# A third casting copy of weights per tile in the first pass, and copies from the first tile on in the second

## The edit

In the first pass GpSimd issues three casting copies per tile, after the stores of pairs 2, 5 and 8, in place of two, after those of pairs 2 and 7, and goes on until slab 59 has been copied (before: slab 51). The second pass issues three per tile as before, but from n = 1 on in place of n = 2, and from slab 60 on.

```diff
-CAST_A = 52
+CAST_A = 60
...
                 for p in range(11 if fed(n) else 0):
                     for t in fed(n):
                         store_h(t, p)
-                    if n >= 3 and p in (2, 7):
-                        cast_dram(min(NDIRECT + 2 * (n - 3) + p // 5 + 1, CAST_A))
+                    if n >= 3 and p in (2, 5, 8):
+                        cast_dram(min(NDIRECT + 3 * (n - 3) + p // 3 + 1, CAST_A))
...
                 if 1 <= n <= NT:
                     end_columns(n - 1, range(8))
                     edges(n - 1)
-                    if n >= 2:
-                        cast_dram(min(CAST_A + 3 * (n - 1), NSLAB))
+                    cast_dram(min(CAST_A + 3 * n, NSLAB))
```

## The program it belongs to

```python
for layer in range(2):
    h = rmsnorm(x, g[0])
    h = mixer_ab(h, ...) if layer == 0 else mixer_c(h, ...)   # gMLP + pooling, or gated short conv
    x = x + rmsnorm(h, g[1])
    h = swiglu(rmsnorm(x, g[2]), w_gate, w_up, w_down)        # 1024 -> 2816 -> 1024
    x = x + rmsnorm(h, g[3])
```

## Baseline

| | |
|---|---|
| median of three runs (lowest to highest) | 4293.76 us (4211.85 to 4447.56) |
| the profiled execution, its own time | 4148.73 us |
| its span on the slowest core (all cores) | 4147.2 us (4115.2 to 4147.2) |
| TensorE busy | 3939.4 us, 95% of the span |
| chain that ended last | PE 87%, DMA 5%, DVE 4% |
| DMA, mean over the span | 932.99 MB, 225 GB/s |
| queue of GpSimd's transfers | 154.17 MB, 13.4% of 16 engines' span |

### Profiler output for the unedited kernel

How to read it: one execution, slowest core, us unless ns; L and a number is a source line. 1 busy time by engine, 2 the same in 40 slices (tenths; PEclk the granted TensorE clock), 3 DMA queues, 4 the chain that set the end, 5 groups by cost and what they waited for, 6 DMA issues and landing times.

```text
span 4147.2 us, 66662 instructions; the slowest of 8 cores (4115.2 to 4147.2 us)
## 1 busy us (share of the span) xinstructions
PE 3939.4 (95%) x19878; PEld 1943.0 (47%) x19878; DVE 1926.4 (46%) x3880; ACT 1668.3 (40%) x3050; POOL 333.4 (8%) x786
## 2 busy tenths in 40 slices
PE   4679999999999999999999998899999999999998
PEld 2334444444545554444444444444444444454564
DVE  4555555555555524567666666662212222222222
ACT  4533555555555623344444444442221222222222
POOL 0000000001000110111111111110000000000000
PEclk8789999999999999999999999999999999999999
DMA  6468777777898895488888888786555565666774
GB/s 203 143 205 277 218 230 220 227 229 230 232 236 246 246 300 212 162 251 246 263 252 247 274 256 242 217 287 224 195 180 197 190 205 199 205 219 206 236 243 151
DMA packets 263260, 932.99 MB, mean 225 GB/s; under 512 B 28128, under 2 KB 64096, under 8 KB 258144
## 3 DMA queue, kind: packets, MB, share of 16 engines
q1 hardware_dynamic: 229200, 774.56, 58.6%
q0 software_dynamic: 33712, 154.17, 13.4%
HBM read 820.61 MB, written 170.93 MB: 239 GB/s over the span
## 4 chain that ended last, share of the span: by engine, by line
PE 87%; DMA 5%; DVE 4%; issue 2%; ACT 1%; SPq 0%; DVEq 0%; ACTq 0%; POOLq 0%
PE PS L616 42%; PE PS L583 28%; PE PS L539 10%; DMA RG<-wbf 2%; PE PS L523 2%; PE PS L504 2%; PE PS L494 2%; DMA X<-wsrc 1%; PE PS L459 1%; DMA wbf<-RG 1%; DMA X<-wbf 1%; DVE XG L1045 1%; DVE H L1147 0%; DVE CV L1246 0%; DVE CV L1241 0%
## 5 line engine op out<-in xcount | busy, mean ns | idle before, releaser
L616 PE MATMUL PS<-XG,RG 128*128 128x512 bf16 (+2 forms) x4752 | 981.7, 366 | 12.7 <-DVE RG L1293 9.8
L616 PEld LDWEIGHTS PS<-XG,RG 128*128 128x128 bf16 x4752 | 465.5, 98 | 506.5 <-issue 23.5
L583 PE MATMUL PS<-ARENA,RG 128*128 128x512 bf16 (+2 forms) x3080 | 652.9, 369 | 38.7 <-DMA RG<-wbf 28.8
L844 ACT ACTIVATE SQ<-PS 128x512 bf16<-128x512 f32 (+2 forms) x416 | 235.1, 565 | 695.1 <-PE PS L583 694.4
L1027 DVE TENSOR_TENSOR SQ<-SQ 128x512 bf16<-128x512 bf16 (+5 forms) x312 | 113.2, 363 | 844.2 <-ACT SQ L844 794.7
L583 PEld LDWEIGHTS PS<-ARENA,RG 128*128 128x128 bf16 x3080 | 305.0, 99 | 367.1 <-issue 61.9
L539 PE MATMUL PS<-XG,RG 128*128 128x512 bf16 (+2 forms) x1920 | 393.1, 363 | 2.9 <-DVE XG L1194 2.6
L616 PE MATMUL PS<-XG,X 128*128 128x512 bf16 (+2 forms) x1696 | 341.7, 359 | 2.5 <-DVE XG L1194 2.4
L1147 DVE TENSOR_TENSOR H<-H,R 128x512 f32<-128x512 f32 (+2 forms) x416 | 265.3, 643 | 79.0 <-ACT R L735 78.5
L616 PE MATMUL PS<-XG,CB 128*128 128x512 bf16 (+1 forms) x1472 | 299.6, 363 | 0.0
L539 PEld LDWEIGHTS PS<-XG,RG 128*128 128x128 bf16 x1920 | 188.2, 98 | 199.3 <-issue 7.6
(11 more groups left out here) (134 smaller groups left out, 4128.2 us busy)
## 6 DMA issues: line engine op xcount, KB each, us to landing
RG<-wbf SPq DMA_DIRECT2D x377, 512.0 KB, 5.2
RG<-wbf SPq DMA_DIRECT2D x128, 704.0 KB, 5.9
X<-wbf SPq DMA_DIRECT2D x152, 512.0 KB, 5.7
RG<-wbf SPq DMA_DIRECT2D x80, 768.0 KB, 6.6
CB<-wbf SPq DMA_DIRECT2D x92, 512.0 KB, 4.9
XA<-wbf SPq DMA_DIRECT2D x77, 512.0 KB, 4.8
X<-wsrc SPq DMA_DIRECT2D x64, 512.0 KB, 8.7
h0d<-CB POOLq DMA_DIRECT2D x99, 256.0 KB, 4.7
```

The lines of the kernel that those rows point to most:

```text
L583: ins = pe.matmul(PS[:, b, 0:Te], s3[:, kc, col:col + 128], rhs(kc), start=kc == 0, stop=kc == nk - 1)
L616: ins = pe.matmul(PS[:, b, 0:Te], s3[:, kc, u * 128:u * 128 + 128], xg[:, kc, 0:Te], start=kc == 0, stop=kc == 7)
L844: act.activation(out=s[:, 0:Te], in_=PS[:, b, 0:Te], func=AF.Square, scale=1.0, bias=0.0).then_inc(square.sem, square.tick("post", k, t, i))
```

## Measured

New time over old: 0.9972, so close to no change.

The changed kernel takes 0.9972 of the time before, with a 95% interval of 0.996 to 0.9984: some 11.6 us of 4149 faster. Over ten runs each the medians are 4137.84 us (lowest 4134.22) after and 4252.81 us (lowest 4147.41) before. In some executions one half of the chip or both ran at a lower clock: the medians hold them and the ratio leaves them out, which is why the two medians lie further apart than the ratio says.

The account below looks back on a forecast made before the run. TensorE was taken to bound the kernel, busy 95% of the span. Returning 8 to 14 us late and paying 3 to 7 us in the first pass gave some 7 us net; 4230 us was predicted, between 4125 and 4350.

Parts of the forecast that it names:

- Where TensorE would wait: Wide first-pass tiles have room (DMA share 0.72); the halo tile (0.97) and late second-pass stretches (near 0.9) leave TensorE idle.
- The term returned in the late steps: Second pass, steps 9 to 11: three copies leave each step, and 8 to 14 us of some 29 us weight waits return.
- the sum: Late second-pass gain of 8 to 14 us against first-pass cost of 3 to 7 us: net some 7 us faster.
- The term paid in the first pass: Halo tile and the tiles after it: one more copy costs 1 to 2 us each, 3 to 7 us in all.
- The feared side: Halo tile: the third copy delays its loads and later tiles' loads, some 25 us more, about 4310 us; no separate chance.
- One tile earlier: Second pass: copies begin one tile earlier and end at step 8 in place of 11; no size of its own.

## Afterwards

### Why the prediction was right, and where its sizes were off

**The main cause.** The nine casting copies that used to lie in steps 9 to 11 of the second pass (the last three that held copies, ahead of tiles of 384 columns) delayed the ring loads of the down-projection weights: those loads landed in 19.5 us with the copies and in 5.7 without, and TensorE caught up with them. It was not a wait for the copied data itself: the slabs that the second pass loads, 32 to 51, had all been copied in the first. Taking the copies out of these steps cut the waits for weights by 14.4 us and the second pass by 15.6 us in the mean of eight cores. Put back into these steps, with the same number of copies in each pass as the changed kernel, they took the whole gain away (1.0006 of the time before, 0.9996 to 1.0016), and the loads landed in 20.3 us again. With the late steps emptied but without the earlier start of the second pass, the kernel took 0.9973 (0.9962 to 0.9984) of the time before, as much as with the whole change (0.9972).

The Trainium skill, page "DMA: Bandwidth & Descriptors", section "Queues, rings and completion order", says that each DMA engine goes round between the queues it has work for, a packet at a time. That fits loads and copies that slow each other down; no run here shows the packets' order.

**Where TensorE would wait.** The prediction said that the weight stream has room in wide tiles of the first pass and none late in the second. Right. From its first copy to the halo tile the first pass took the same 653.5 us with two copies per tile as with three, and 653.6 with five. In the pass as a whole the 28 copies cost 3.3 us (1158.9 us, the mean of the three kernels that issue the same 28 there, against 1155.6, the mean of three with 20; kernels with the same first pass differ by up to 4.3 us), and the second pass returned 15.6.

**The term returned in the late steps.** It was put at 8 to 14 us, a share of the 29 us of waits seen on the slowest core that was estimated and not worked out, so that part of its closeness is luck. In the mean of the eight cores 15.6 us came back (10.3 on the slowest core of the two profiled executions). This is the term that was sized too small, and with it the net of 7 us, where 11.6 were measured. Two things were left out of it. The matmuls behind a wait run slower for a while: 22 of them took 6.65 us behind a wait of 9.77 us and 3.74 us in a full stream, and in the mean TensorE's busy time in the second pass fell by 3.6 us along with its waits. And the sum took the copies at 11 to 12 us to landing, the median of the whole kernel, while the eight large ones (704 KB) among these nine took 16.5 us there.

**What was given back.** The prediction had nothing for the place to which the large copies move. They now lie in steps 5 to 8 of the second pass, and waits of 2.74, 6.35 and 7.67 us appeared behind them on the slowest core, where there had been almost none. With the large slabs copied in the first pass instead, these three waits were gone and the second pass was another 5.9 us shorter in the profile; its time was not resolved.

**The term paid in the first pass.** Put at 3 to 7 us, all of it in the halo tile and the tiles after it, it was 4.5 us in the profile of the change, all of it there, and 3.3 us in the mean of three. The feared side, a third copy that chokes the halo tile, did not come: its DMA share was 0.94 after and 0.97 before, and TensorE idled 7.4 us in it after and 8.4 before. It is real further on: with five copies per tile, 50 in all, the first pass grew by some 31 us, all from the halo tile on, and all of the gain was gone (0.9995). The four cores that wait most had their second pass shortened by 30 us in that kernel, and so ended where they had been before.

**One tile earlier.** The earlier start of the second pass was counted as part of the emptying. On its own it took 0.9993 (0.9984 to 1.0003) of the time before, not told apart from no change, and it adds nothing that the timing resolves once the first pass does 28 copies (0.9972 with it, 0.9973 without).

**The time itself.** 4230 us does not follow from the sum, which takes 7 us from a median of 4293.76. It was placed between the profiled execution (4148.73) and three timed runs that all lay above it; the median of ten came out at 4137.84, near the low end of the range, and lies inside it because the range is wide. The ratio is the better measure: 0.2% forecast, 0.28% measured.

### What to carry to other kernels

Background transfers cost nothing where the foreground stream has slack: the wide tiles of the first pass took the same 653.5 us with 12, 18 or 30 copies among them. Where the stream has none they make the engine wait, so before spreading them evenly look for the stretches with the least work per byte streamed, here the narrow tiles, and keep them free. Look at the largest transfers and at those issued together first: on the slowest core, three copies of 704 KB made waits of 7 to 10 us in narrow tiles of the second pass and of 2.6 to 6.8 us in wide ones, three of 512 KB waits of 0.5 to 6.4 us in narrow ones. The landing time of the foreground loads beside them (5.7 us against 19.5) shows the harm directly. Moving more of them is not always better: 28 copies in the first pass brought 0.28%, and 50 brought nothing, because 20 of those 50 fell into the halo tile and the tiles after it. Filling the wide tiles alone, with five copies each, was not tried.

### What the runs showed of the hardware that was not expected

In the two executions below, one core of each neighbouring pair waits 1.8 to 3.1 times as long for its weights as the other, and it is not always the same one. Before, cores 0 to 7 waited 16.3, 28.8, 30.9, 17.4, 9.6, 29.4, 30.7 and 14.1 us in the second pass; in the kernel with the late copies put back the pairs read 31.6 and 12.3, 13.7 and 27.1, 25.2 and 12.9, 24.2 and 8.7. The Trainium skill, "HBM Reference", section "Specifications (TRN2)", says that the two cores of a domain share its bandwidth, which agrees with waits that come in pairs; why one of the two loses is not shown by any run here.

The price of a copy in the first pass was not constant. Among the wide tiles, 18 more copies cost less than 0.2 us in all; from the halo tile on, 12 more cost 31 us (534.0 us against 502.6).
